# Moving the scaling, rounding and low parts of a normalised tile between weight units in a one-core transformer trunk

### Which function is being tuned?

```python
def rmsnorm(x, gain=None):
    y = x * lax.rsqrt(jnp.mean(x * x, axis=-1, keepdims=True) + EPS)
    return y if gain is None else y * gain

def modulate(h, shift, scale):
    return h * (1.0 + scale) + shift

def conv_ffn(h, w_up, conv_w, w_down):
    u = dwconv3(h @ w_up, conv_w)
    g, v = jnp.split(u, 2, axis=-1)
    return (jax.nn.silu(g) * v) @ w_down

# in each layer i
xl = xl + g1 * yl
xl = xl + g2 * conv_ffn(modulate(rmsnorm(xl), sh2, sc2), ffn_w_up[i], ffn_conv[i], ffn_w_down[i])
```

### What does the change do?

In all three norms, `norm_point` assigns the same operations to other units. On ScalarE the eight `norm_hi` go from two each in units 6 to 9 to two in unit 6, three in unit 7 and one each in units 8, 9 and 10. On VectorE `scaled` goes from units 5 to 8 to units 5 to 10, and `low` from units 6 to 10 to units 6 to 12. No operation is added or taken away, and no wait is changed.

```diff
--- before.py
+++ after.py
@@ -724,9 +724,15 @@
 
                 if u == 5:
                     norm_root(n_norm)
-                if u in (6, 7, 8, 9):
-                    norm_hi(n_norm, 2 * u - 12)
-                    norm_hi(n_norm, 2 * u - 11)
+                if u == 6:
+                    norm_hi(n_norm, 0)
+                    norm_hi(n_norm, 1)
+                if u == 7:
+                    norm_hi(n_norm, 2)
+                    norm_hi(n_norm, 3)
+                    norm_hi(n_norm, 4)
+                if u in (8, 9, 10):
+                    norm_hi(n_norm, u - 3)
 
 
             def up_copy(phase, j, which, h):
@@ -1334,25 +1340,19 @@
                     norm_inverse(n_norm)
                     scaled(n_norm, 0)
                     scaled(n_norm, 1)
+                if u == 6:
+                    low(n_norm, 0)
                     scaled(n_norm, 2)
-                if u == 6:
-                    scaled(n_norm, 3)
-                    low(n_norm, 0)
                 if u == 7:
                     low(n_norm, 1)
+                    scaled(n_norm, 3)
+                    low(n_norm, 2)
                     scaled(n_norm, 4)
-                    low(n_norm, 2)
-                    scaled(n_norm, 5)
-                if u == 8:
-                    scaled(n_norm, 6)
-                    low(n_norm, 3)
-                    scaled(n_norm, 7)
-                    low(n_norm, 4)
-                if u == 9:
-                    low(n_norm, 5)
-                if u == 10:
-                    low(n_norm, 6)
-                    low(n_norm, 7)
+                if u in (8, 9, 10):
+                    low(n_norm, u - 5)
+                    scaled(n_norm, u - 3)
+                if u in (11, 12):
+                    low(n_norm, u - 5)
 
             def add_shift(n_norm, h, n, used, dst):
```

### Where does the old version spend its time?

One profiled execution on the slowest core, in us unless ns is written; L12 is line 12 of the kernel. 1 busy time (PEld: TensorE's weight loads), 2 busy tenths in 40 slices (PEclk: granted clock), 3 DMA queues, 4 the chain that ended last, 5 costly groups with the idle time before them and its releaser, 6 DMA issues.

```text
span 2666.9 us, 40070 instructions
## 1 busy us (share of the span) xinstructions
PE 2603.5 (98%) x14498; PEld 2207.6 (83%) x14498; DVE 2024.3 (76%) x2664; ACT 1284.1 (48%) x1727; POOL 198.4 (7%) x301
## 2 busy tenths in 40 slices
PE   5999999998999999999999999999999999999998
PEld 3666888876888888888888888888888888888887
DVE  5776988676788888997778689978888867775543
ACT  4322233477655555555444454445555545554443
POOL 1000222000000000110111001101000000000000
PEclk8999999998999999999999999999999999999999
DMA  8764988433568887886899769978688756665553
GB/s 312 270 237 162 302 285 270 127 103 134 182 205 261 267 273 224 278 285 203 285 291 289 254 228 333 334 251 275 211 264 266 261 178 191 189 190 183 183 183 130
DMA packets 464926, 623.54 MB, mean 234 GB/s; under 512 B 18772, under 2 KB 404214, under 8 KB 457616
## 3 DMA queue, kind: packets, MB, share of 16 engines
q1 hardware_dynamic: 424256, 450.94, 51.0%
q0 software_dynamic: 40208, 170.51, 19.9%
q10 hardware_dynamic: 320, 0.13, 0.0%
HBM read 619.41 MB, written 2.10 MB: 233 GB/s over the span
## 4 chain that ended last, share of the span: by engine, by line
PE 86%; DVE 7%; ACT 3%; issue 2%; DMA 1%; SPq 0%; ACTq 0%; POOL 0%; DVEq 0%
PE ps L1856 46%; PE ps L1858 23%; PE ps L1846 4%; PE ps L1847 2%; PE ps L1717 2%; PE ps L1773 2%; DVE w_lo L1098 2%; PE ps L1774 2%; PE ps L1775 2%; PE ps L1785 1%; ACT w_hi L602 1%; DMA first_x<-in_w_ada_dram 1%; ACT rot L651 1%; DVE xm L1317 0%; DVE s_max L1427 0%
## 5 line engine op out<-in xcount | busy, mean ns | idle before, releaser
L602 ACT ACTIVATE w_hi<-raw 128x1024 fp32r<-128x1024 f32 (+1 forms) x800 | 830.4, 1040 | 830.2 <-PE ps L1858 519.5
L1098 DVE TENSOR_TENSOR w_lo<-raw,w_hi 128x1024 fp32r<-128x1024 f32 (+1 forms) x800 | 956.5, 1200 | 355.4 <-ACT w_hi L602 354.0
L1856 PE MATMUL ps<-xs,w_hi 128*128 128x512 f32 x2944 | 1042.2, 399 | 2.6 <-DVE w_lo L1098 2.5
L1858 PE MATMUL ps<-xs,w_lo 128*128 128x256 f32 x2944 | 824.5, 280 | 0.0
L1856 PEld LDWEIGHTS ps<-xs,w_hi 128*128 128x128 f32 x2944 | 554.1, 188 | 136.6 <-issue 6.4
L1858 PEld LDWEIGHTS ps<-xs,w_lo 128*128 128x128 f32 x2944 | 557.1, 189 | 3.3 <-issue 3.1
L1856 PE MATMUL ps<-act,w_hi 128*128 128x512 f32 x1408 | 496.7, 398 | 0.0
L1858 PE MATMUL ps<-act,w_lo 128*128 128x256 f32 x1408 | 394.7, 280 | 0.0
L1856 PEld LDWEIGHTS ps<-act,w_hi 128*128 128x128 f32 x1408 | 264.3, 188 | 63.5
L1858 PEld LDWEIGHTS ps<-act,w_lo 128*128 128x128 f32 x1408 | 265.9, 189 | 0.0
L1856 PE MATMUL ps<-xs_sin,w_hi 128*128 128x512 f32 x704 | 250.9, 400 | 1.0 <-DVE w_lo L1098 0.8
(11 more groups left out here) (250 smaller groups left out, 3219.8 us busy)
## 6 DMA issues: line engine op xcount, KB each, us to landing
raw<-in_ffn_w_up_dram SPq DMA_DIRECT2D x352, 512.0 KB, 4.5
ada_ring<-in_w_ada_dram POOLq DMA_DIRECT2D x168, 512.0 KB, 5.4
raw<-in_ffn_w_down_dram SPq DMA_DIRECT2D x128, 512.0 KB, 3.5
raw<-in_attn_w_qkv_dram SPq DMA_DIRECT2D x96, 512.0 KB, 5.2
broad_ring<-in_w_ada_dram POOLq DMA_DIRECT2D x48, 1024.0 KB, 5.9
raw<-in_sconv_w_in_dram SPq DMA_DIRECT2D x96, 512.0 KB, 5.9
raw<-in_ffn_w_down_dram SPq DMA_DIRECT2D x64, 384.0 KB, 3.1
ada_ring_kv<-in_w_ada_dram POOLq DMA_DIRECT2D x40, 512.0 KB, 6.2
```

What stands on the lines that cost most here:

```text
L602: nc.scalar.activation(w_hi[:, slot, 0:n_tiles, :], raw[:, slot, 0:n_tiles, :], ACT.Copy).then_inc(hi_made, 1)
L1098: nc.vector.tensor_tensor(w_lo[:, slot, 0:n_tiles, :], raw[:, slot, 0:n_tiles, :], w_hi[:, slot, 0:n_tiles, :], ALU.subtract).then_inc(lo_ ...
L1856: mm(ps[:, bank + m, :], w_hi[:, slot, t, cols], src[:, tile + t, :], start=(is_first and t == 0), stop=False)
L1858: last = mm(ps[:, bank + m, 0:T], w_lo[:, slot, t, cols], src[:, tile + t, 0:T], start=False, stop=(is_last and t == n_tiles - 1))
```

### How long did it take before?

| | |
|---|---|
| median of three runs | 2668.62 us (2666.45 to 2671.15) |
| the profiled execution's own time | 2668.62 us |
| its span in the profile | 2666.9 us, granted TensorE clock 0.986 |
| TensorE (PE) busy | 2603.5 us, 98% |
| VectorE (DVE) busy | 2024.3 us, 76% |
| ScalarE (ACT) busy | 1284.1 us, 48% |
| in 786 to 806 us: PE, DVE, ACT busy of 20 us | 18.64, 19.89, 13.39 us |
| in 806 to 826 us | 20.00, 18.58, 12.05 us |
| the taps of one half slab in the chain of waits, DVE L1373 and L1379 | 0.80 and 0.88 us |

### What was expected?

The prediction took TensorE to bound the kernel. Delays of 7.9 us, about 8.5 us and 7.9 us at the three norms, with nothing given back, made +24 us and a forecast of 2692.5 us, range 2682 to 2699 us.

### Did it help?

New time over old: 1.0125, so slower.

The changed kernel takes 2696.27 us (median of 4 runs, 2687.25 to 2704.83) against 2667.53 us before: the ratio is 1.0125 with a 95% interval of 1.0099 to 1.015, which is 26 to 40 us more. The ratio is not the quotient of the two medians: that is 1.0108, 28.7 us, and lies inside the interval. All 21 executions of the changed kernel on record have a median of 2699.15 us. The profiled execution took 2695.99 us with a span of 2694.3 us; TensorE's mean granted clock went from 0.986 to 0.983. The instruction count is the same, 40070.

What follows compares the result with a forecast made beforehand.

Steps and rivals of the forecast that it cites:

- TensorE sets the pace: Whole kernel: TensorE almost never idles; at the first norm hand-over its only gap is 1.29 us, ended by VectorE's w_lo.
- ScalarE and VectorE alternate: Units 8 to 10: rounding the tile scaled in the same unit makes the engines alternate, 4.7 us against TensorE's 2.8.
- The last low part: Fourth unit, first norm: low part behind low, taps and the fifth's w_lo ends at 808.7 instead of 800.9, +7.9 us.
- The sum of the three late starts of unit 11: Three norm hand-overs: +7.9, about +8.5 and +7.9 us; TensorE is full afterwards, nothing given back: +24 us.
- The other side: Norm hand-overs: w_hi not held back, earlier w_lo removes gaps, about 2 us earlier, 2666.5 us; chance of faster 0.02.

### Why the prediction had the delays right and their cost too low

The forecast was 2692.5 us, 24 us more than the 2668.6 before, with a range up to 2699. The measured ratio of 1.0125 on the time before is 33 us, 2702 us, above that range; the median of the four executions, 2696.27 us, lies inside it. Below, the cost of a norm is the time between two copies of an accumulator in the trace, one ahead of the norm and one behind it, against the same in the kernel before: 10.35, 11.17 and 10.28 us, 31.8 us in all. Units 8 to 11 are the first to fourth unit that reads the normalised tiles.

1. **TensorE sets the pace, and moved work of the other engines matters only where it makes TensorE wait.** Right. Outside the norms no loss shows: the rest of the profiled execution was 4 us shorter than before, by the pace and the clock of stretches that the change does not touch. Nothing was given back behind the norm either: TensorE is busy 20.00 of 20 us behind the first norm in both kernels once the clock is back.

2. **ScalarE and VectorE alternate, at 4.7 us a unit against 2.8.** Right, and the larger half of the cost. After the change VectorE's `w_lo` stood 4.73 us apart, with 1.93 and 1.92 us of waiting for `w_hi`. With ScalarE's rounding moved one unit later, and nothing else, the waits were gone and the cost fell from 31.8 to 14.2 us. Both engines work off their instructions in program order, so a `w_hi` stood behind the rounding of a tile that VectorE had yet to scale. The Trainium skill says so in "PSUM — Partial Sum Buffer", section "Engine vs sequencer instructions": the queues of ScalarE and VectorE are strictly first in, first out. The trace agrees, by the 1.93 us that VectorE waited. The weights were not what held `w_hi` back: those of unit 9 were asked for at 774.38 us, a load took 3.3 to 5.3 us here, and its `w_hi` started at 792.42.

3. **The last low part, put behind the taps and one more `w_lo`, holds up the fourth unit (unit 11) to 808.7 us, 7.9 us later than before.** Right to 0.1 us: TensorE began that unit at 808.67, and measured from the copy ahead of the norm in each trace that is 7.8 us later. With this low part alone moved ahead of that `w_lo`, the cost fell from 31.8 to 19.5 us. With this and ScalarE's rounding one unit later the kernel took 0.9998 of the time before (0.9978 to 1.0017), so these two delays and what hangs on them are the whole of the loss.

4. **The sum of the three late starts of unit 11, 7.9 + 8.5 + 7.9 = 24.3 us, taken as the whole cost.** This is the step that failed. It is the cost of the waits and left out what they do to TensorE's clock. Unit 11 was costed as if TensorE would take it up at the speed at which it had stopped. In the trace the granted clock was 0.50 behind the gap of 3.82 us ahead of unit 11, and the pairs of `w_hi` and `w_lo` matmuls came 0.64 us apart where they come 0.35 us apart at a full clock; the clock was back at 1.00 only from about 814 us. Eight pairs at 0.29 us more are 2.3 us. With spare matmuls in the gaps, no wait being shortened, the clock stayed at 1.00 and the three norms cost 8.03, 8.34 and 7.82 us, 24.2 in all, next to the forecast 24.3. That the two agree to 0.1 us is partly luck, as a single norm can be off by about 1 us by TensorE's pace. The clock is the rest: 31.8 - 24.2 = 7.6 us, 2.5 a norm; the pace hardly enters here, as it was the slower one behind each norm in both kernels. The Trainium skill tells this in "TensorE: Matmul & The Clock Gate", section "What's actually happening": an idle TensorE is at 1.2 GHz and a busy one at 2.4, and activity releases the throttle. The rows 0.50 and 1.00 agree with its two levels.

5. **The range.** It was built around the waits with a few us on each side and ended at 2699. With the clock term the middle would have been 2668.6 + 24.3 + 7.6 = 2700.5.

6. **The other side, that without a hold on `w_hi` the gaps would close and the kernel be about 2 us faster.** The chip did not show it. With that hold taken away alone (ScalarE's rounding one unit later) the kernel was 0.52% slower than before, because the last low part still came late and its one gap of 4.31 us brought the half clock too. With the last low part moved forward as well the time was the same as before. There the `w_lo` of unit 9 did come 2.4 us earlier against the copy ahead of the norm, as forecast, and its gap closed, but one of 1.51 us ahead of unit 11, ended by the last low part, took its place.

The main cause of the measured outcome, then: after each of three norms TensorE waits for low parts that come late (at the first norm 2.4 us ahead of unit 10 and 3.8 us ahead of unit 11, where unit 10 itself ran slowly into that second wait), since ScalarE and VectorE hand a tile over within one unit and the last low part stands too far back. That delay is 24.2 us in all, and 7.6 us more pass at the half clock that the idle time brings.

### What carries over to other kernels?

Where two in-order engines each do a step for the next stage and a step for each other, leave one unit of distance between producing and consuming; handing over within the same unit turns two parallel queues into one serial chain, here 4.7 us against 2.8. Place the last piece that a consumer needs by the consumer's own deadline, not by an even spread. And when a change opens gaps of some us on a TensorE that was hardly ever idle, add to the waits what the clock will take behind them: here 2.5 us on top of 8.

### What did the runs show of the hardware that was not expected?

- **The half clock came behind gaps of 2.4 us, not behind every one.** In the changed kernel, gaps of 1.26 and 2.42 us with a unit between them were followed by 0.57 in 800 to 804 us at the first norm; with the last low part moved forward, nearly the same two gaps (1.21 and 2.37 us) left the clock at 1.00 there, and only the third (2.44 us) was followed by half speed. The other two norms show the same: 2.41 and 2.38 us were followed by 0.57, 2.37 and 2.42 us were not. The gap of 1.29 us of the kernel before and that of 1.51 us with ScalarE's rounding one unit later and the last low part moved forward never were. Which of two such gaps brings it was not found.
- **Half speed in unit 10 cost nothing.** At the first norm TensorE ran half of unit 10 at the half clock, but unit 11 had to wait for its low part anyway: it began 42.9 us after the copy ahead of the norm, both in the changed kernel and with the gaps filled, where the clock stayed full. Only the slow part of unit 11 reached the end.
- **TensorE has two paces at a granted clock of 1.00.** Slabs of the same 32 pairs of matmuls take 11.09 us in some stretches and 11.31 us in others, in every kernel here. Before, from 826 to 1087 us, a slab took 11.09 us and from 1099 to 1271 us 11.31; in the changed kernel the order was the other way round. That moves a trace by several us with no wait in it. The kernel with both delays put right came 12.6 us shorter in its profile than the one before (2654.3 us) while its norms cost 0.3 us; how much of this is the pace and how much the clock elsewhere was not taken apart. What chooses the pace was not tried and stays open.
